# Pooling ahead of the p2 projection, with the order of splits, side loads and dots changed

### Which function is being tuned?

```python
def multiscale_pool(p, w_grp, scale):
    ...
    for g, w in enumerate(POOL_WINDOWS):            # 2, 4, 8, 16
        sl = slice(g * POOL_GW, (g + 1) * POOL_GW)  # 128 columns a group
        lo = jnp.clip(t - w // 2, 0, L)
        hi = jnp.clip(t + w // 2, 0, L)
        ...
        outs.append((jnp.take(csg, hi, axis=1) - jnp.take(csg, lo, axis=1)) / cnt - pf[..., sl])
    y = jnp.einsum('blgc,gcd->blgd', pooled, w_grp).reshape(B, L, D_POOL)
    return y * scale

# second_block
hx = modulate(rmsnorm_2(x, norm1_g), sh1, sc1)      # h * (1 + sc1) + sh1
hc = modulate(rmsnorm_2(ctx, norm1_g), csh1, csc1)
zx = hx @ w_in                                      # p, q, k, v: 512 columns each
zc_kv = hc @ w_in[:, kv_cols]
pool_x = multiscale_pool(px, pool_w, pool_scale)
attn_x = neighbourhood_attention(qx, kx, vx, kc, vc, na_rpb)
x = x + g1 * (jnp.concatenate([pool_x, attn_x], axis=-1) @ w_out)
h2 = modulate(rmsnorm_2(x, norm2_g), sh2, sc2)
x = x + g2 * peer(h2, peer_wq, peer_keys, peer_u, peer_v)
```

### What does the change do?

Pooling is linear and acts along the tokens, so it is moved in front of the projection. Eight products of the normed rows `xs_ffn` with the band matrix give the pooled rows transposed, VectorE multiplies them by the column `sc1` (a shift that is the same for all tokens falls out of window mean minus self), and p2 becomes 32 float32 products, one for each of 8 chunks of the contraction and 4 windows, each window of 32 tokens in a column group of its own. One transpose then takes the place of the four pooling products. p2 is no longer split. The splits of v2 come before the softmax on both engines. The load of the context is issued one step of the feed-forward part later, `pool_w` behind the first `w_out2` panel. The columns of sh1, csh1, sc1 and csc1 are finished in steps 3 and 4 of the feed-forward part and not in step 0. VectorE's dots at "k2" and "scores" change their places between the other work; their number stays.

```diff
--- before.py
+++ after.py
@@ -98,7 +98,7 @@
     oT_hi=7936, oT_lo=16768, merged=8704, mergedT_hi=11776, mergedT_lo=17536,
     xs_ffn=10752, hn_hi=12544, hn_lo=13312, hid=14080, silu=14592, hid_hi=15104, hid_lo=15488,
     ctx=3072, h_T=5120, h_hi=7936, mid_g=1024, g1row=2048,
-    c_cols=18304, ada_rows0=9728, ada_rows1=14720,
+    c_cols=18304, pool_x=1024, ada_rows0=9728, ada_rows1=14720,
     warm=19584, kT2=15872, v2=17280, qz=18816, px=15872, pooled=15360, h_own=12800, q_rows=15360, k_rows=14080,
     na_probs=11776, na_probs_T=14080, pool_w=14848, mix_own=1024, out_rows=5120,
     h2_T=7168, h2_copies=10752, h2_own=18304, wq_rows=16896, h2_rep=8704, pqz=11776, keys_T=3072, s_work=14336, cand=14592, cand_work=14848,
@@ -189,7 +189,7 @@
         if u >= 1:
             block(("down", u - 1), "w_down", FU * (u - 1), FU // P, 0, D, True)
     for name, j in (("k2", 2), ("q2", 1), ("p2", 0), ("v2", 3)):
-        panel((name,), "w_in2", D, 512 * j, 512, name != "q2")
+        panel((name,), "w_in2", D, 512 * j, 512, name not in ("q2", "p2"))
     for j in range(2):
         panel(("w_out2", j), "w_out2", D, 512 * j, 512, False)
     for j in range(4):
@@ -433,7 +433,7 @@
         kT2 = cut(place("kT2", 4 * N_KEYS2), N_KEYS2)
         v2 = cut(place("v2", 3 * 512), 512)
         qz = place("qz", HG * 2 * P).rearrange("p (g c n) -> p g c n", g=HG, c=2)
-        px = place("px", 512)[HALO_T, :]
+        px, pool_x = place("px", P), cut(place("pool_x", DC * P), P)
         pooled = cut(place("pooled", 4 * OWN), OWN)
 
         h_own, mix_own = (cut(place(name, DC * OWN), OWN) for name in ("h_own", "mix_own"))
@@ -829,23 +829,36 @@
             turn(("k2_T",), [(k_rows[:, c * P:(c + 1) * P], c * HALO) for c in range(4)], freed("k2", 0))
             turn_parts(("q2_T",), q_rows, freed("q2"))
 
+            for j in range(2):
+                bank = take("pool_x", j)
+                for c in range(4):
+                    ins = e.matmul(bank[:, c * P:(c + 1) * P], xs_ffn[HALO_T, (4 * j + c) * P:(4 * j + c + 1) * P], band, start=True, stop=True)
+                ins.then_inc(*fills("pool_x", j))
+                give("pool_x", j)
             for g in range(HG):
                 bank = take("na_scores", g)
-                keep_warm(bank, 4 if g == 0 else 0)
                 for w in (freed("q2_T"), freed("k2_T"), *[freed("k2_ctx", c) for c in range(4)]):
                     pe.wait_ge(*w)
                 for c in range(2):
                     ins = e.matmul(bank[:, 0:N_KEYS2], qz[:, g, c, :], kT2[:, 2 * g + c, :], start=c == 0, stop=c == 1)
                 ins.then_inc(*fills("na_scores", g))
                 give("na_scores", g)
-            whole(token_panel(("p2",), h_parts, mix_in, (HALO_T,)))
+            bank = take("p2")
+            for n, i in enumerate(span["p2",]):
+                w = chunks(i, raw_flat)
+                pe.wait_ge(*in_slot(i))
+                pe.wait_ge(*freed("pool_x", n))
+                for k in range(4):
+                    for g in range(4):
+                        tok = slice(g * OWN, (g + 1) * OWN)
+                        ins = e.matmul(bank[tok, 0:P], pool_x[:, 4 * n + k, tok], w[:, k, g * P:(g + 1) * P], start=n == k == 0, stop=n == 1 and k == 3)
+                if n == 0:
+                    ins.then_inc(*frees(i))
+            ins.then_inc(*fills("p2"))
+            release[i] = full("p2")
+            give("p2")
             value_part([(0, KEYS2[0])], False)
-            bank = take("pool")
-            pe.wait_ge(*freed("p2", 0))
-            for g in range(4):
-                ins = e.matmul(bank[:, g * OWN:(g + 1) * OWN], px[:, g * P:(g + 1) * P], band[:, g * OWN:(g + 1) * OWN], start=True, stop=True)
-            ins.then_inc(*fills("pool"))
-            give("pool")
+            turn(("pool",), [(px, 0)], freed("p2"))
             value_part([(1, KEYS2[1]), (2, KEYS2[2])], True)
             release[span["v2",][-1]] = full("v2", 2)
             bank = take("pool_w")
@@ -1132,8 +1145,7 @@
             e.activation(h_parts.hi[:, :, HALO_T], h_T[:, :, HALO_T], ACT.Copy).then_inc(*h_rounded.inc("x"))
             for c in (0, 2):
                 copy_out(kT2[:, c, HALO:N_KEYS2], psum("k2_ctx", c)[:, 0:T], "k2_ctx", c)
-            hi_until(("q2",), 0)
-            hi_until(("p2",), 0)
+            hi_until(("v2",), 0)
             copy_out(q_rows, psum("q2")[:, :], "q2")
 
             act.wait_ge(*zeros_set.at("qz"))
@@ -1142,11 +1154,10 @@
                 r, c = slice(h % 2 * NA_D, (h % 2 + 1) * NA_D), h // 2
                 ins = e.activation(qz[r, h // HB, c % 2, h % HB * OWN:(h % HB + 1) * OWN], psum("q2_T")[r, c * OWN:(c + 1) * OWN], ACT.Copy, scale=NA_D ** -0.5)
             ins.then_inc(*gives("q2_T"))
-            hi_until(("v2",), 0)
             for g in range(HG):
                 act.wait_ge(*na_max.at(g))
                 e.activation(na_probs[g], psum("na_scores", g)[:, 0:N_KEYS2], ACT.Exp, bias=na_nmax[:, g:g + 1], accum_out=na_tot[:, g:g + 1]).then_inc(*gives("na_scores", g))
-            copy_out(px, psum("p2", 0)[HALO_T, :], "p2", 0)
+            copy_out(px, psum("p2")[:, 0:P], "p2")
             copy_out(v2[HALO_T, 0, :], psum("v2", 0)[HALO_T, :], "v2", 0)
             hi_until(("w_out2", 0), 0)
             copy_out(v2[:, 1, :], psum("v2", 1)[:, :], "v2", 1)
@@ -1484,10 +1495,12 @@
                     for s, name in enumerate(names):
                         ins = e.tensor_copy(mcol[name], psum("ada_T", p)[:, s:2 * DC:2])
                     ins.then_inc(*gives("ada_T", p))
-                    dve.wait_ge(*freed("ada_T", p))
-                    for name in names:
-                        mod_columns(name, p)
-                mods()
+                if u in (3, 4):
+                    dve.wait_ge(*freed("ada_T", u - 3))
+                    for name in PARTS_PE[u - 3]:
+                        mod_columns(name, u - 3)
+                if u >= 4:
+                    mods()
                 if u == 6:
                     for t in range(NT):
                         dve.wait_ge(*squared.at("ctx", t))
@@ -1527,16 +1540,19 @@
             dve.wait_ge(*own_copied.at("h"))
             dve.wait_ge(*h_rounded.at("x"))
             e.tensor_tensor(h_parts.lo[:, :, HALO_T], h_T[:, :, HALO_T], h_parts.hi[:, :, HALO_T].bitcast(F32), ALU.subtract).then_inc(*h_split.inc("x"))
-            ada_chunks(ada_at_point["k2"][0:1])
             for c in (1, 3):
                 copy_out(kT2[:, c, HALO:N_KEYS2], psum("k2_ctx", c)[:, 0:T], "k2_ctx", c)
+            ada_chunks(ada_at_point["k2"][0:1])
+            blocks_until(("v2",), -1)
             ada_chunks(ada_at_point["k2"][1:2])
-            blocks_until(("q2",), 0)
+            copy_out(k_rows, psum("k2", 0)[HALO_T, :], "k2", 0)
             ada_chunks(ada_at_point["k2"][2:3])
-            copy_out(k_rows, psum("k2", 0)[HALO_T, :], "k2", 0)
             copy_out(kT2[:, :, 0:HALO], cut(psum("k2_T")[:, 0:4 * HALO], HALO), "k2_T")
-            blocks_until(("p2",), 0)
-            ada_chunks(ada_at_point["k2"][3:])
+            for j in range(2):
+                c = slice(4 * j, 4 * j + 4)
+                dve.wait_ge(*full("pool_x", j))
+                e.tensor_tensor(pool_x[:, c, :], cut(psum("pool_x", j)[:, :], P), mcol["sc1"][:, c].unsqueeze(2).to_broadcast([P, 4, P]), ALU.mult).then_inc(*gives("pool_x", j))
+            blocks_until(("v2",), 0)
 
 
             dve.wait_ge(bias_in, 16)
@@ -1549,9 +1565,7 @@
                 dve.wait_ge(*freed("na_scores", g))
                 own(e.reciprocal(na_inv[:, g:g + 1], na_tot[:, g:g + 1]))
                 e.tensor_scalar(na_probs[g], na_probs[g], na_inv[:, g:g + 1], None, ALU.mult).then_inc(*na_probs_done.inc(g))
-            ada_chunks(ada_at_point["scores"][0:2])
-            blocks_until(("v2",), 0)
-            ada_chunks(ada_at_point["scores"][2:])
+            ada_chunks(ada_at_point["scores"])
             mods()
             copy_out(pooled, cut(psum("pool")[:, 0:4 * OWN], OWN), "pool")
             ada_chunks(ada_at_point["soft"])
@@ -1838,7 +1852,7 @@
                 if i >= R:
                     sp.wait_ge(*release[i - R])
                 e.dma_start(raw_flat(i), a["stream"][b.at:b.at + P * b.kc * b.n].rearrange("(p n) -> p n", p=P)).then_inc(slot_in[i % R], 16)
-                if i == span["gate_up", 3][0]:
+                if i == span["gate_up", 4][0]:
 
                     for h in range(2):
                         sp.wait_ge(*freed("w_out", h, 0))
@@ -1847,7 +1861,7 @@
                 if i == span["w_out2", 1][-1]:
                     sp.wait_ge(*freed("mix", 1))
                     e.dma_start(keys_T, a["keys_T"].rearrange("p (c n) -> p c n", n=NKEYS)).then_inc(keys_in, 16)
-                if i == span["v2",][-1]:
+                if i == span["w_out2", 0][-1]:
                     sp.wait_ge(*freed("ffn_acc", 1))
                     e.dma_start(pool_w, a["pool_w"].rearrange("p (g n) -> p g n", g=4)).then_inc(pool_w_in, 16)
```

### What did one profiled run look like?

The page is one execution under the profiler, slowest core; times in us unless marked ns, Lnnn a source line. Parts: engine busy times, 40 slices in busy tenths (PEclk is TensorE's granted clock), DMA queues, the critical chain, the costliest instruction groups (busy, mean ns, idle before and its releaser), DMA issues.

```text
span 488.4 us, 5171 instructions; the slowest of 8 cores (482.8 to 488.4 us)
## 1 busy us (share of the span) xinstructions
PE 383.4 (79%) x1867; PEld 245.4 (50%) x1867; DVE 318.3 (65%) x562; ACT 214.7 (44%) x297; POOL 124.0 (25%) x162
## 2 busy tenths in 40 slices
PE   5699997999897889998889889999993045536454
PEld 4586864666545666665557587578463000002011
DVE  2668518888769588768888777652557898343243
ACT  3559218765837365656788836601232110000011
POOL 5013941010400100000000011002017778777200
PEclk9789998999998888999999999899998566559779
DMA  8999999999999999999999995997958999999960
GB/s 184 312 322 308 345 328 342 324 326 321 315 338 339 338 335 306 339 336 327 337 330 334 342 320 197 299 333 276 291 205 226 318 331 333 311 323 331 318 253 18
DMA packets 28569, 147.87 MB, mean 303 GB/s; under 512 B 3432, under 2 KB 3464, under 8 KB 17664
## 3 DMA queue, kind: packets, MB, share of 16 engines
q1 hardware_dynamic: 13968, 95.73, 59.5%
q0 software_dynamic: 14192, 51.12, 32.2%
q10 hardware_dynamic: 384, 0.70, 0.5%
HBM read 147.40 MB, written 0.13 MB: 302 GB/s over the span
## 4 chain that ended last, share of the span: by engine, by line
PE 39%; DMA 25%; POOL 11%; DVE 9%; issue 8%; ACT 6%; POOLq 0%; SPq 0%; DVEq 0%; ACTq 0%
PE bank L576 22%; DMA sb_raw<-stream 15%; POOL sb_tile L1831 10%; DMA sb_tile<-peer_v,sb_expert 8%; DVE sb_lo L1261 4%; PE bank L793 3%; ACT sb_hi L950 3%; PE bank L751 2%; DMA sb_ada<-ada_wT 2%; PE bank L547 2%; PE bank L603 1%; PE bank L924 1%; PE bank L537 1%; ACT sb_xs_ffn L962 1%; PE bank L682 1%
## 5 line engine op out<-in xcount | busy, mean ns | idle before, releaser
L1261 DVE TENSOR_TENSOR sb_lo<-sb_raw,sb_hi 128x2048 fp32r<-128x2048 f32 (+2 forms) x65 | 144.7, 2242 | 28.7 <-ACT sb_hi L950 28.5
L950 ACT ACTIVATE sb_hi<-sb_raw 128x2048 fp32r<-128x2048 f32 (+2 forms) x65 | 120.9, 1877 | 36.0 <-DMA sb_raw<-stream 35.7
L924 PE MATMUL bank<-sb_tile,sb_spread 128*32 128x512 f32 x128 | 42.1, 842 | 61.7 <-DMA sb_tile<-peer_v,sb_expert 61.3
L1680 DVE CUSTOM_DVE_ANT_0 sb_dot_junk<-sb_tile,sb_h_rep 128x1024 bf16<-128x1024 f32 x32 | 38.7, 1224 | 41.3 <-DMA sb_tile<-peer_u,sb_expert 41.0
L924 PEld LDWEIGHTS bank<-sb_tile,sb_spread 128*32 128x32 f32 x128 | 5.7, 127 | 95.8 <-issue 65.6
L1786 POOL DMA_DIRECT2D sb_ada<-ada_wT x32 | 17.4, 544 | 136.0 <-DVE sb_mod L1230 136.0
L1230 DVE CUSTOM_DVE_ANT_0 sb_ada_junk<-sb_ada,sb_c_rows 128x1024 bf16<-128x1024 f32 x32 | 38.6, 1226 | 9.9 <-DMA sb_ada<-ada_wT 9.2
L576 PE MATMUL bank<-sb_hi,sb_xnT_hi 128*96 128x512 f32 (+3 forms) x96 | 37.8, 397 | 1.8 <-ACT sb_hi L950 1.6
L1203 ACT ACTIVATE sb_act_w<-sb_dots 128x4 f32<-128x4 f32 (+1 forms) x10 | 2.0, 204 | 84.3 <-DVE sb_dots L1680 84.3
L1831 POOL DMA_INDIRECT sb_tile<-peer_v,sb_expert x32 | 36.4, 1137 | 9.8 <-issue 9.1
L1831 POOL DMA_INDIRECT sb_tile<-peer_u,sb_expert x32 | 34.0, 1063 | 17.8 <-issue 9.1
(11 more groups left out here) (369 smaller groups left out, 679.6 us busy)
## 6 DMA issues: line engine op xcount, KB each, us to landing
sb_raw<-stream SPq DMA_DIRECT2D x84, 1024.0 KB, 19.5
sb_ada<-ada_wT POOLq DMA_DIRECT2D x32, 512.0 KB, 11.0
sb_raw<-stream SPq DMA_DIRECT2D x4, 576.0 KB, 18.1
sb_raw<-stream SPq DMA_DIRECT2D x2, 768.0 KB, 19.4
sb_ctx<-ctx SPq DMA_DIRECT2D x1, 1024.0 KB, 25.9
sb_keys_T<-keys_T SPq DMA_DIRECT2D x1, 1024.0 KB, 16.8
sb_xB<-x ACTq DMA_DIRECT2D x1, 512.0 KB, 6.8
sb_xA<-x SPq DMA_DIRECT2D x1, 512.0 KB, 6.6
```

The source lines that it names most:

```text
L924: ins = e.matmul(acc[h][g * OWN:(g + 1) * OWN, :], spread[:, k, :], tile[:, h * 512:(h + 1) * 512], start=k < HB, stop=k >= N_PICKS - HB)
L950: e.activation(hi_flat(i), raw_flat(i), ACT.Copy).then_inc(hi_done, 1)
L1261: e.tensor_tensor(lo_flat(i), raw_flat(i), hi_flat(i).bitcast(F32), ALU.subtract).then_inc(lo_done, 1)
L1680: e.tensor_tensor_reduce(dot_junk[k % 2], tile, h2_rep, 1.0, 0.0, ALU.mult, ALU.add, dots[:, k:k + 1]).then_inc(*u_dotted.inc(k))
```

### How long did it take before?

| | before |
|---|---|
| median of 3 runs | 494.79 us (493.42 to 496.53) |
| profiled execution, its own time | 490.5 us |
| its span, slowest core | 488.4 us |
| spans of the 8 cores | 482.8 to 488.4 us |
| PE busy | 383.4 us (79%) |
| DVE busy | 318.3 us (65%) |
| ACT busy | 214.7 us (44%) |
| DMA | 147.87 MB, mean 303 GB/s |

### What did the forecast say?

TensorE's chain between the second projection panels and the peer part was taken to bind, with the final gathers hanging on it; 5.5 + 0.8 - 2.7 - 0.2 = 3.4 us saved, plus some tenths, gave 491.1 us, range 486.8 to 495.3.

### What happened to the run time?

Run time went down by 1.4%.

| | before | after |
|---|---|---|
| median, 10 runs each | 494.18 us | 487.18 us (485.21 to 493.47) |
| ratio, 95% interval | | 0.986 (0.9821 to 0.99) |
| profiled execution, its own time | 490.5 us | 486.04 us |
| its span, slowest core | 488.4 us | 484.0 us |
| PE busy | 383.4 us | 371.2 us |

The kernel is 7.0 us faster; the interval of the ratio is 4.9 to 8.8 us of 494.18.

The account below looks back on a forecast made before the run.

Parts of the forecast that it names:

- p2: Second projection product on TensorE's chain: 32 short products, 64 records, take 2.7 us in place of 5.53 us.
- What binds: Between second projection panels and peer part TensorE's back-to-back chain binds; savings there move the closing peer_v gathers forward.
- The scaling from the w_q panels: For p2: a quarter of the columns in twice the records, from 3.64 us, would take 1.8 us.
- the 0.9 us put on top: For p2: short products hardly overlap as well as the w_q panels, so 2.7 us instead of 1.8 us.
- The rival of the forecast: In p2: 64 short records don't overlap, 0.12 us each, 7.7 us; kernel 496.4 us; no chance of its own.
- The pooling products: Before the scores: eight replace 1.18 us of warming, priced at nothing; after p2: 0.81 us removed, 0.2 us transpose added.
- the v2 splits: Before the softmax: VectorE's two splits of v2 fit in its gaps; no saving was priced for them.
- its some tenths on top: At the softmax: a shorter queue saves some tenths of a us beyond the 3.4 us.
- The sum: On TensorE's middle chain: 5.5 + 0.8 - 2.7 - 0.2 = 3.4 us saved, and some tenths.
- Side loads and modulation columns: In the stretch bound by the stream, whose bytes don't change: moving them later is worth nothing.

### Why the forecast of 491.1 us had the right sign and too small a size

The main cause: TensorE's own chain between the attention projections and the mixing product became 5.9 us shorter (43.40 to 37.54 us, medians of the 8 cores), because p2's products are shorter and because VectorE's splits of v2 come early enough for TensorE to arrive sooner. The kernel went from 494.18 to 487.18 us, ratio 0.986 (0.9821 to 0.99). That lies near the lower end of the forecast's range of 486.8 to 495.3 us, and it is faster by over 1%, to which the forecast gave a chance of 0.33 against 0.59 for within 1%. Four figures for the stretch from the turning of the mix rows to the `pool_w` product show how the two parts depend on each other (in the first row only VectorE's splits differ between the columns, in the second those of ScalarE too):

| | v2 splits late | v2 splits early |
|---|---|---|
| p2 as a split panel, pooled behind it | 43.4 us | 41.8 us |
| pooling ahead of p2, short products | 44.7 us | 37.5 us |

Pooling ahead with late splits gained nothing (ratio 1.0019, 0.9962 to 1.0075): TensorE waited 4.8 us for VectorE's first `lo` block of v2 and then ran at half clock for a while, which cost another 1.4 to 2.7 us. Early splits alone gave 1.6 us (ratio 0.9942, 0.989 to 0.9994). Together they gave 5.9 us.

Point by point:

- **What binds.** The forecast had TensorE's chain in the middle and the gathers behind it, so that a saving in the middle moves the end. That held: from the `pool_w` product to the first gather it is 28.5 us in both kernels. From the gathers on, the profiled executions of the six kernels took 119.7 to 123.2 us, and from the start to the turning of the mix rows 286.5 to 292.6 us. Against that scatter neither a loss nor a gain in these parts is shown.
- **p2.** Put at 2.7 us, after 5.5 us before; it measured 1.9 us. The scaling from the w_q panels (3.64 x 2 / 4 = 1.8 us) was right, and the 0.9 us put on top, for short products overlapping badly, were not needed: 64 records of 128 columns took 1.95 us in the timeline, 30 ns each, and 16 full-width records of 128 columns take the same 1.95 us, 122 ns each. The Trainium skill, TensorE: Matmul & The Clock Gate, section "Why this matters for your kernels", says that products with few output rows run side by side when each goes to a column group of its own, with 2.38 times measured for three groups. The trace agrees, with 4.0 times for four groups of products with 128 columns. The rival of the forecast, 0.12 us for each of the 64 and a slower kernel at 496.4 us, did not occur.
- **The pooling products.** Priced at nothing as they replace the warming, and the transpose at 0.2 us in place of 0.8 us. Both held: scores start 16.2 us behind the mix rows in both kernels (17.7 us on two cores of the kernel before, where earlier products ran at half clock), and between the parts of v2 the 0.81 us went down to 0.11 us.
- **The step that failed: the v2 splits.** The forecast said that they fit in VectorE's gaps, which is true, and put nothing in the sum for their coming earlier; its some tenths on top were for the softmax. It read TensorE's chain as products back to back, with no wait between them. That was the chain of the one core whose scores ran at half clock (4.33 us in place of 2.63). The other seven waited 1.3 to 1.4 us for VectorE inside v2. So the first part of v2, from its start to the pooling products, was 7.1 us long on core 0 (315.92 to 323.06 us) and 5.6 us after the change (313.61 to 319.22 us on core 3). These 1.5 us were missing in the sum. The sum also let p2's saving stand by itself; with the splits left late all of it turned into a wait.
- **The sum.** Forecast 3.4 us and some tenths (from 494.79 to 491.1 us). Of the difference to the 5.9 us measured, 0.8 us is p2's over-priced term and 1.5 us the wait that was not seen. Measured on the stretch: 3.6 us for scores and p2 together (8.0 to 4.4 us on cores 0 and 3), 1.5 us for the first part of v2, 0.8 us for the pooling products, in all 5.9 us. The interval of the ratio, 4.9 to 8.8 us, holds that. Whether the last 1.1 us of the 7.0 are anything but scatter is open. The two cores of the kernel before that took 44.9 us for the stretch, and not 43.4, may be a part of it, as the time is that of the slowest core; that is not shown.
- **Side loads and modulation columns.** Priced at nothing. Put into the kernel before by themselves they gave 1.0004 (0.9957 to 1.005); taken out of the changed kernel they left 0.9873 (0.9765 to 0.9981) against 0.986, with the stretch at 37.54 us. That fits the price of nothing, to about 2 us by the first of these intervals (0.9957 of 494 us); the second is wider. VectorE's dots, which changed their places, were not tried by themselves.

### What carries over to other kernels?

When a product is made shorter, ask what the next one waits for and when that is ready: here a saving of 3.6 us on TensorE was worth nothing until the elementwise splits of the next product's operand, on VectorE and ScalarE, stood ahead of the softmax instead of behind it. The Trainium skill, Perfetto Trace Analysis, section "Optimization Strategies", puts it as working on the engines that hold the matmul engine up; the 4.8 us that TensorE waited for VectorE with the short p2 and late splits are such a case. And read the waits of several cores before calling a chain gapless, as the slowest core may be the one whose clock fell and which therefore did not wait.

### What was not expected of the hardware?

- Short float32 products in four column groups cost 30 ns a record (64 in 1.95 us, 128 columns each, 32 columns of weights), with a weight load for each.
- The score products took 2.63 us on seven cores of the kernel before and 4.33 us on one, each behind the same four warming products and 0.75 us of idling; the granted clock of that core was 0.55 to 0.60 from 310 to 314 us. With the pooling products in place of the warming there was no idling, and all eight cores took 2.60 us. In three profiled executions each it was four of 24 cores with the warming and idling, and none of 24 with the pooling products. The exchange was not tried by itself.
- A wait of 4.8 us of TensorE was followed by a granted clock of 0.50 and by products that took 2.02 us for 1.08, so the wait cost about 1.5 us more than its length on the slowest core: the 16 products from there on took 5.45 us, against 3.94 us for the same ones in the kernel before. On the other cores it cost 1.4 to 2.7 us more.
- A wait of 2.1 us ahead of the context products was followed by a granted clock of 0.50 and 1.5 us of loss on two cores of the kernel before, and by no fall on five cores of the changed kernel.
